# Matrix-memory numerators as three fp32r products in the first layer, and the second layer's attention keys split at other places

## The chip, the cores and the metric

The kernel runs on one core of a Trainium2 chip. The metric is the device time of one launch in microseconds. TensorE (PE) multiplies, VectorE (DVE) and ScalarE (ACT) do element-wise work, GpSimd (POOL) a little more, and SyncE (SP) issues nearly all DMAs. Each engine works through its own instructions in order and waits on semaphores that the others raise.

## What is computed

Two layers over 256 latent tokens and 256 context tokens, width 1024, all in float32. A layer is a feed-forward block, a token mixer, and a second feed-forward block; each ends in a residual and a layer norm. The context is dropped after the second layer's mixer. The two parts of the mixer that matter here, cut from the reference:

```
# matrix memory (mLSTM), 4 heads, forwards and backwards over the tokens, first context then latent
s   = einsum('bhtd,bhsd->bhts', qc, kc) * exp(d_log - m_t[..., None])
num = w_inter[..., None] * einsum('bhtd,bhde->bhte', qc, C) + einsum('bhts,bhse->bhte', s, vc)
den = w_inter * einsum('bhtd,bhd->bht', qc, n) + sum(s, axis=-1)
h_out = num / maximum(abs(den), exp(-m_t))[..., None]

# differential attention, 4 heads, two query and key halves of 64 each
s = einsum('bhjqd,bhjkd->bhjqk', q, k) * (DA_HALF ** -0.5)
p = softmax(s, axis=-1)
w = p[:, :, 0] - lam * p[:, :, 1]
o = einsum('bhqk,bhkd->bhqd', w, v)
```

## The kernel before

All activations of both streams stay on chip; token tiles are 128 wide, so there are four (`TT`): two of context, two of latent. Weights stream in as chunks of 1024 x 128 numbers. Every chunk is split into a high part, rounded to fp32r (a coarser float32 type), and a low part, the rest: ScalarE writes `w_hi`, VectorE `w_lo` (`split`, `ahead`), four chunks ahead of TensorE. A product is then three fp32r matmuls, high by high, high by low and low by high (L1080 to L1082). A chunk of eight weight tiles is 24 such matmuls.

`proj_order` writes out by hand the order of the mixer's first part. TensorE, ScalarE and VectorE all walk through this list, each doing its own share of a step; `evacuation_order` alters it slightly for the last two. After the projections for queries, keys and values come the four heads of the matrix memory. A head has the steps `ml_s` (scores of four key tiles: TensorE multiplies, ScalarE makes decay factors `xt` by exponentials, VectorE multiplies both into the weights `pw` and masks the diagonal), two filler chunks of other projections, `ml_n` 0 and 1 (numerators of token tiles 0 and 1), a third filler, `ml_h` 0 (transposition), `ml_n` 2, `ml_h` 1, `ml_n` 3, a fourth filler, `ml_h` 2 and 3, and a fifth filler. The fillers use two PSUM banks in turn, so a filler needs the one before the last evacuated. In the second layer only the latent tiles 2 and 3 have numerators.

The scores are made in one pass over all 512 tokens instead of chunks of 64, so a numerator of token tile t is a sum over its key tiles (`KEYS`), forwards `n = 0` and backwards `n = 1`:

```
for n, w in enumerate("fb"):
    keys = KEYS[w, t]
    for s in keys:
        m = pe.matmul(ps[NUMERATOR[t % 2][n]][:, 0:257], pw[:, n, s, t * P:(t + 1) * P], vaug[:, s, head, :],
```

`pw` are the weights and `vaug` the values with a column of ones behind them, which gives the denominator as column 257. Both are plain float32. TensorE waits until all eight pieces of `pw` of the head are there (`pw_ready`). The queries and keys of these scores are split into high and low parts by `ml_high` and `ml_low`.

The mixer's second part, gates and attention, has its own list (`gate_order`). In the second layer there are eight attention units, two query tiles for each of four heads, one for every two pairs of chunks. `scores` multiplies queries with keys and makes softmax weights on VectorE and ScalarE, `turn` transposes the weights on TensorE and copies them on ScalarE, `outputs` multiplies them with the values. Between them stand the chunks of the gates: `gs`, `gm` (eight tiles, a tanh on ScalarE) and `sc` (four tiles), `ml` (eight tiles), whose sums VectorE takes. The queries and keys of heads 1 to 3 are split inside this list (`head_parts`): `q_high` and `k_high` on ScalarE, `q_low` and `k_low` on VectorE. The keys of even and odd heads have two buffers, `ks_even` and `ks_odd`.

## Time and profile before

| | us |
|---|---|
| median of three timed runs | 2361.49 (2361.27 to 2366.37) |
| profiled execution, its own time | 2363.27 |
| its span, first to last instruction | 2361.5 |
| TensorE busy | 2331.1 (99%) |
| VectorE busy | 1640.1 (69%) |
| ScalarE busy | 1018.4 (43%) |

The span lacks what lies around the instructions of an execution, some 1.8 us here. The granted clock of TensorE shows 9 (90% or more of full speed) in all 40 slices of the page, so it is at the upper of its two levels, 2.4 GHz. A busy TensorE is no proof that nothing can be won: the page counts time in which a matmul is under way, and matmuls overlap each other, so the distance between starts tells what one costs. A matmul on plain float32 operands appears as two records.

### The profile page before, as it was taken

Reading aid. Unit: us, or ns where it says so; the run is one execution under the profiler, and the core shown is the slowest. Engines: PE = TensorE matmul, PEld = TensorE weight load, DVE = VectorE, ACT = ScalarE, POOL = GpSimd, SP = SyncE. Lnnn points to the kernel's source line nnn. Section 1 sums busy time; section 2 is a strip of 40 time slices with the busy share of each in tenths; the row PEclk is TensorE's granted clock in tenths of the full one; section 3 lists DMA queues with packets and bytes.
Section 4 is the critical chain, followed back from the end, with each engine's and each line's share of the span. In section 5 each row is a group of like instructions: output and inputs, shape, how many; then the busy total and the mean of one; then the engine's idle time right before and its main releaser. Section 6 shows DMA issues by size and latency. Waiting matters only on the chain.

```text
span 2361.5 us, 35457 instructions
## 1 busy us (share of the span) xinstructions
PE 2331.1 (99%) x12846; PEld 2024.7 (86%) x12846; DVE 1640.1 (69%) x2735; ACT 1018.4 (43%) x1725; POOL 195.6 (8%) x186
## 2 busy tenths in 40 slices
PE   8999999999999999999999999999999999999998
PEld 5788889888888888898888898888898898999997
DVE  6998577456657655669885368887665767778876
ACT  5423224434447544363222264322245457656554
POOL 2111000000000000021110000111000000001220
PEclk9999999999999999999999999999999999999999
DMA  8787475232222332338783328775534434556654
GB/s 276 238 250 243 122 213 149 81 98 72 72 63 81 90 85 72 112 90 249 236 245 115 96 76 252 236 234 180 177 110 121 112 107 113 148 142 197 190 162 140
DMA packets 540056, 356.87 MB, mean 151 GB/s; under 512 B 15206, under 2 KB 490896, under 8 KB 539920
## 3 DMA queue, kind: packets, MB, share of 16 engines
q1 hardware_dynamic: 538472, 354.70, 51.2%
q8 instruction: 83, 1.36, 0.2%
q10 hardware_dynamic: 1448, 0.38, 0.1%
q14 instruction: 53, 0.43, 0.1%
HBM read 337.20 MB, written 17.83 MB: 150 GB/s over the span
## 4 chain that ended last, share of the span: by engine, by line
PE 90%; DVE 4%; issue 2%; DMA 1%; ACT 1%; SPq 1%; POOL 0%; DVEq 0%; ACTq 0%; POOLq 0%
PE ps L1080 24%; PE ps L1082 24%; PE ps L1081 24%; PE ps L1446 2%; PE ps L1378 2%; PE ps L1380 2%; PE ps L1379 2%; PE ps L1093 1%; DVE w_lo L2298 1%; PE ps L1172 1%; PE ps L1174 1%; PE ps L1173 1%; PE ps L1479 1%; DMA raw<-in_w_in 1%; PE ps L1095 1%
## 5 line engine op out<-in xcount | busy, mean ns | idle before, releaser
L2298 DVE TENSOR_TENSOR w_lo<-raw,w_hi 128x1024 fp32r<-128x1024 f32 (+3 forms) x430 | 501.6, 1167 | 439.6 <-ACT w_hi L1585 434.7
L1585 ACT ACTIVATE w_hi<-raw 128x1024 fp32r<-128x1024 f32 (+3 forms) x430 | 423.3, 985 | 846.2 <-PE ps L1082 665.8
L1080 PE MATMUL ps<-u_hi,w_hi 128*128 128x512 f32 (+2 forms) x2176 | 781.1, 359 | 1.6 <-DVE w_lo L2298 1.5
L1082 PE MATMUL ps<-u_hi,w_lo 128*128 128x512 f32 (+2 forms) x2176 | 773.1, 355 | 0.0
L1081 PE MATMUL ps<-u_lo,w_hi 128*128 128x512 f32 (+2 forms) x2176 | 772.8, 355 | 0.0
L1080 PEld LDWEIGHTS ps<-u_hi,w_hi 128*128 128x128 f32 x2176 | 411.1, 189 | 60.4 <-issue 2.1
L1082 PEld LDWEIGHTS ps<-u_hi,w_lo 128*128 128x128 f32 x2176 | 410.9, 189 | 58.2
L1081 PEld LDWEIGHTS ps<-u_lo,w_hi 128*128 128x128 f32 x2176 | 411.3, 189 | 55.3
L2716 DVE SCALAR_TENSOR_TENSOR ada_acc<-ada_in_up,cs,ada_acc 128x512 f32<-128x512 f32 x378 | 275.5, 791 | 0.5 <-DMA ada_in_up<-in_w_ada 0.5
L1080 PE MATMUL ps<-g,w_hi 128*128 128x512 f32 (+1 forms) x572 | 206.8, 362 | 0.0
L1082 PE MATMUL ps<-g,w_lo 128*128 128x512 f32 (+1 forms) x572 | 204.0, 357 | 0.0
L1081 PE MATMUL ps<-g,w_hi 128*128 128x512 f32 (+1 forms) x572 | 203.9, 357 | 0.0
L2230 POOL TENSOR_TENSOR fold<-fold 128x512 f32<-128x512 f32 x64 | 85.2, 1331 | 883.3 <-DMA fold<-fold_out 880.8
L1769 ACT ACTIVATE g<-scr 128x512 f32 (+1 forms) x66 | 41.8, 633 | 201.6 <-DVE scr L2626 201.6
L1080 PEld LDWEIGHTS ps<-g,w_hi 128*128 128x128 f32 x572 | 108.1, 189 | 16.7 <-DVE w_lo L2298 0.5
L1081 PEld LDWEIGHTS ps<-g,w_hi 128*128 128x128 f32 x572 | 108.1, 189 | 16.2 <-issue 0.7
L1082 PEld LDWEIGHTS ps<-g,w_lo 128*128 128x128 f32 x572 | 108.0, 189 | 15.6
L2298 DVE TENSOR_TENSOR w_lo<-h,w_hi 128x1024 fp32r<-128x1024 f32 (+2 forms) x66 | 71.6, 1087 | 26.5 <-ACT w_hi L1585 26.2
L2208 POOL TENSOR_TENSOR scr<-h 128x256 f32<-128x256 f32 x3 | 5.8, 1940 | 985.8 <-DVE h L2506 985.8
L1585 ACT ACTIVATE w_hi<-h 128x1024 fp32r<-128x1024 f32 (+2 forms) x66 | 61.9, 941 | 35.9 <-PE ps L1082 25.6
L1379 PE MATMUL ps<-w_hi,u_lo 128*128 128x512 f32 x192 | 74.8, 389 | 0.0
L1378 PE MATMUL ps<-w_hi,u_hi 128*128 128x512 f32 x192 | 74.8, 389 | 0.0
(365 smaller groups left out, 3593.8 us busy)
## 6 DMA issues: line engine op xcount, KB each, us to landing
raw<-in_ffn_up SPq DMA_DIRECT2D x150, 512.0 KB, 4.6
raw<-in_w_in SPq DMA_DIRECT2D x132, 512.0 KB, 3.7
ada_in_up<-in_w_ada SPq DMA_DIRECT2D x108, 512.0 KB, 4.5
raw<-in_ffn_down SPq DMA_DIRECT2D x67, 384.0 KB, 3.3
fold_out<-ada_acc SPq DMA_DIRECT2D x32, 512.0 KB, 3.3
fold<-fold_out SPq DMA_DIRECT2D x32, 512.0 KB, 5.4
raw<-in_ffn_down SPq DMA_DIRECT2D x42, 320.0 KB, 3.1
h<-in_ffn_up SPq DMA_DIRECT2D x22, 512.0 KB, 4.6
```

What stands on the lines that cost most here:

```text
L1080: pe.matmul(ps[bank][:, cols_of], wh, a_hi, start=a, stop=False)
L1081: pe.matmul(ps[bank][:, cols_of], wh, a_lo, start=False, stop=False)
L1082: m = pe.matmul(ps[bank][:, cols_of], wl, a_hi, start=False, stop=b)
L1378: pe.matmul(ps[t][:, :], u_hi[:, k, own], wh, start=(k == 0), stop=False)
L1379: pe.matmul(ps[t][:, :], u_lo[:, k, own], wh, start=False, stop=False)
L1380: m = pe.matmul(ps[t][:, :], u_hi[:, k, own], wl, start=False, stop=(k == KD - 1))
L1446: m = pe.matmul(ps[NUMERATOR[t % 2][n]][:, 0:257], pw[:, n, s, t * P:(t + 1) * P], vaug[:, s, head, :], start=(s == keys[0]), stop=(s == k ...
L1585: act.activation(hi, whole, ACT.Copy).then_inc(hi_done, 1)
L1769: act.activation(g_hi[:, 2 * i + q // 2, t0:TOK], scr[2 + q // 2][:, t0:TOK], ACT.Copy).then_inc(g_hi_done, 1)
L2230: pool.tensor_tensor(fold[:, 0:n, :], fold[:, 0:n, :], fold[:, n:2 * n, :], ALU.add).then_inc(fold_half, 1)
L2298: dve.tensor_tensor(lo, whole, hi.bitcast(F32), ALU.subtract).then_inc(lo_done, 1)
L2716: dve.scalar_tensor_tensor(ada_acc[:, s, :], w, by, ada_acc[:, s, :], ALU.mult, ALU.add).then_inc(ada_mul, 1)
```

## The change

In the first layer (`layer < DEPTH - 1`) each numerator product becomes three fp32r products. ScalarE copies the values of a head rounded into `vaug_hi` (step `ml_v`) and, after the four scores, the eight pieces of weights into free places (`pw_hi`, step `ml_p`); VectorE subtracts and writes the low parts over the originals (`vaug_low`, `pw_low`). Two semaphores count these pieces, nine a head: `pv_high` and `pv_split`. TensorE waits for five of nine before tiles 0 and 1, and for nine before 2 and 3. The values get a 258th column of zeros. In the second layer's attention list, the high part of the keys moves behind the low part of the queries, the low part of the keys behind the output step, and the first turn with the second scores behind one `sc` chunk.

```
-    order = list(order)
+    order = [step for step in order if layer < DEPTH - 1 or step[0] not in ("ml_v", "ml_p")]
...
-            steps = {0: ("q_high", head), 1: ("q_low", head), 2: ("k_high", head), 3: ("k_low", head)}
-            if p - first in steps:
-                return [steps[p - first]]
+            parts[first] = [("q_high", head)]
+            parts[first + 1] = [("q_low", head), ("k_high", head)]
+            parts[first + 2] = [("k_low", head)]
...
-        if p % every == 0 and v:
-            order += [("turn", v - 1), ("scores", v)]
+        opening = [("turn", v - 1), ("scores", v)] if p % every == 0 and v else []
+        late = every == 2 and v == 1
+        if not late:
+            order += opening
...
         order.append(("sc", p) if p < KD else ("ml", p - KD))
-        if every == 2:
+        if late:
+            order += opening
+        if every == 2 and p % 4 < 2:
             order += head_parts(layer, p)
         if p % every == 0 and (v or every == 1):
             order.append(("outputs", v - 1) if v else ("scores", 0))
-        if every == 1:
+        if every == 1 or p % 4 > 1:
             order += head_parts(layer, p)
...
+    def pw_hi(n, s, b, e):
+
+        if n == 0 and s == 0:
+            return ada_round[:, b:e]
+        if n == 0:
+            return pw_low[:, 0, TT - s, b - s * P:e - s * P]
+        if s == 0:
+            return pw_low[:, 1, 3, b - SEG:e - SEG] if b >= SEG else pw_low[:, 1, 2, b:e]
+        if s == 1:
+            return low_round[:, b:e]
+        return pw_low[:, 1, 2, b - P:e - P] if s == 2 else pw_b3[:, b - SEG:e - SEG]
...
-            pe.wait_ge(pw_ready, 8 * (u + 1))
+            if layer < DEPTH - 1:
+                pe.wait_ge(pv_split, 9 * u + 5 if t < 2 else 9 * (u + 1))
+            else:
+                pe.wait_ge(pw_ready, 8 * (u + 1))
...
+                    rounded = pw_hi(n, s, t * P, (t + 1) * P)
+                    pe.matmul(out[:, 0:258], rounded, vaug_hi[:, s, :], start=begin, stop=False)
+                    pe.matmul(out[:, 0:258], rounded, vaug_low[:, s, head, :], start=False, stop=False)
+                    m = pe.matmul(out[:, 0:258], pw_low[:, n, s, own], vaug_hi[:, s, :], start=False, stop=end)
...
+        def ml_values(layer, head):
+
+            act.wait_ge(evac_dve, BASES[layer, "proj"][2] + PLANS[layer]["mv", 7][3] + 1)
+            if head:
+                act.wait_ge(num_ready, nth_out(layer, head - 1, TT - 1) + 1)
+            act.activation(vaug_hi[:, :, :], vaug[:, :, head, :], ACT.Copy).then_inc(pv_high, 1)
+
+        def ml_weights(layer, head):
+
+            act.wait_ge(s_ready, TT * (HEADS * layer + head + 1))
+            for s in range(TT):
+                for n in range(2):
+                    act.wait_ge(pw_ready, 8 * (HEADS * layer + head) + 2 * s + n + 1)
+                    for b, e in segments(s, n, t0_of(layer))[0]:
+                        m = act.activation(pw_hi(n, s, b, e), pw[:, n, s, b:e], ACT.Copy)
+                    m.then_inc(pv_high, 1)
...
+        def ml_values(layer, head):
+
+            dve.wait_ge(pv_high, 9 * (HEADS * layer + head) + 1)
+            dve.tensor_tensor(vaug_low[:, :, head, :], vaug[:, :, head, :], vaug_hi[:, :, :].bitcast(F32), ALU.subtract
+                              ).then_inc(pv_split, 1)
+
+        def ml_weights(layer, head):
+
+            for s in range(TT):
+                for n in range(2):
+                    dve.wait_ge(pv_high, 9 * (HEADS * layer + head) + 2 * s + n + 2)
+                    for b, e in segments(s, n, t0_of(layer))[0]:
+                        m = dve.tensor_tensor(pw_low[:, n, s, b:e], pw[:, n, s, b:e], pw_hi(n, s, b, e).bitcast(F32),
+                                              ALU.subtract)
+                    m.then_inc(pv_split, 1)
```

Where the new steps stand in `proj_order`: the values of head 0 ahead of its scores, those of a later head behind `qk_low` of that head, the weights behind the four scores. On TensorE the first two numerators of head 0 stand between two filler chunks; L1080 to L1082 (L1101 to L1103 after) are fillers. Before:

```order
L1080 MATMUL ps<-u_hi,w_hi 128x512
L1081 MATMUL ps<-u_lo,w_hi 128x512
L1082 MATMUL ps<-u_hi,w_lo 128x512
L1446 MATMUL ps<-vaug,pw 128x257 x6
L1080 MATMUL ps<-u_hi,w_hi 128x512
```

After (the block has eighteen such rows):

```order
L1102 MATMUL ps<-u_lo,w_hi 128x512
L1103 MATMUL ps<-u_hi,w_lo 128x512
L1477 MATMUL ps<-vaug_hi,ada_round 128x258
L1478 MATMUL ps<-vaug_low,ada_round 128x258
L1479 MATMUL ps<-vaug_hi,pw_low 128x258
L1477 MATMUL ps<-vaug_hi,pw_low 128x258
L1478 MATMUL ps<-vaug_low,pw_low 128x258
L1479 MATMUL ps<-vaug_hi,pw_low 128x258
L1477 MATMUL ps<-vaug_hi,low_round 128x258
L1478 MATMUL ps<-vaug_low,low_round 128x258
L1479 MATMUL ps<-vaug_hi,pw_low 128x258
L1477 MATMUL ps<-vaug_hi,ada_round 128x258
```

Six plain products became eighteen with other operands, at the same place.

On ScalarE at the start of head 0, `xt<-ps,nam` is the first score exponential and `scr_78<-ps,cols` the last evacuation ahead of it. Before:

```order
L1585 ACTIVATE w_hi<-raw 128x1024
L1881 ACTIVATE scr_78<-ps,cols 128x512
L1921 ACTIVATE xt<-ps,nam 128x128
L1923 ACTIVATE xt<-xt 128x128
L1927 ACTIVATE xt<-ps,am 128x384
```

After:

```order
L1617 ACTIVATE w_hi<-raw 128x1024
L1913 ACTIVATE scr_78<-ps,cols 128x512
L1988 ACTIVATE vaug_hi<-vaug 128x1032
L1953 ACTIVATE xt<-ps,nam 128x128
L1955 ACTIVATE xt<-xt 128x128
L1959 ACTIVATE xt<-ps,am 128x384
```

The fourth row from below is the new copy of the values; the rest stands there before as well. Behind the last exponential of head 0, `w_hi` is the high part of a weight chunk and `dqk<-ps,cols` the evacuation of the first filler. Before:

```order
L1927 ACTIVATE xt<-ps,am 128x128
L1585 ACTIVATE w_hi<-raw 128x1024
L1881 ACTIVATE dqk<-ps,cols 128x512
L1585 ACTIVATE w_hi<-raw 128x1024 x2
L1845 ACTIVATE ysc_hi<-scr_80 128x512
L1960 ACTIVATE qk_hi<-qt 128x512
```

After:

```order
L1959 ACTIVATE xt<-ps,am 128x128
L1997 ACTIVATE ada_round<-pw 128x512
L1997 ACTIVATE pw_low<-pw 128x128
L1997 ACTIVATE pw_low<-pw 128x256
L1997 ACTIVATE pw_low<-pw 128x384
L1997 ACTIVATE low_round<-pw 128x512
L1997 ACTIVATE pw_low<-pw 128x256
L1997 ACTIVATE pw_low<-pw 128x128 x2
L1997 ACTIVATE pw_b_111<-pw 128x256
L1617 ACTIVATE w_hi<-raw 128x1024
L1913 ACTIVATE dqk<-ps,cols 128x512
```

Nine copies now stand ahead of the split and the evacuation.

On ScalarE in the second layer's attention, unit 0 and 1: `wgt_t` is the copy of the turned weights, `ks_odd` the high part of head 1's keys, `junk` the output step. Before:

```order
L1585 ACTIVATE w_hi<-h 128x512
L1585 ACTIVATE w_hi<-raw 128x1024
L2062 ACTIVATE scr_80<-ps,cols 128x256
L2012 ACTIVATE wgt_t<-ps 128x512
L2001 ACTIVATE scr_78,att<-ps,att 128x512
L2001 ACTIVATE scr_79,att<-ps,att 128x512
L1585 ACTIVATE w_hi<-raw 128x512
L1992 ACTIVATE ks_odd<-dqk 64x512 x2
L2019 ACTIVATE junk,ssq<-oda 128x128
```

After:

```order
L1617 ACTIVATE w_hi<-h 128x512
L2041 ACTIVATE ks_odd<-dqk 64x512 x2
L1617 ACTIVATE w_hi<-raw 128x1024
L2111 ACTIVATE scr_80<-ps,cols 128x256
L1617 ACTIVATE w_hi<-raw 128x512
L2061 ACTIVATE wgt_t<-ps 128x512
L2050 ACTIVATE scr_78,att<-ps,att 128x512
L2050 ACTIVATE scr_79,att<-ps,att 128x512
L2068 ACTIVATE junk,ssq<-oda 128x128
```

The keys moved ahead of the 1024-column split, and the 512-column split ahead of the copy of the weights. On VectorE a little later, `oda` is the output step and `ks_odd` the low part of the same keys. Before:

```order
L3060 TENSOR_SCALAR oda<-ps,att 128x128
L2298 TENSOR_TENSOR w_lo<-h,w_hi 128x1024
L3107 SCALAR_TENSOR_TENSOR zp_138<-scr_81,ps 128x256
L2298 TENSOR_TENSOR w_lo<-h,w_hi 128x512
L3029 TENSOR_TENSOR ks_odd<-dqk,ks_odd 64x512 x2
L2298 TENSOR_TENSOR w_lo<-raw,w_hi 128x1024
```

After:

```order
L3128 TENSOR_SCALAR oda<-ps,att 128x128
L3097 TENSOR_TENSOR ks_odd<-dqk,ks_odd 64x512 x2
L2349 TENSOR_TENSOR w_lo<-h,w_hi 128x1024
L3175 SCALAR_TENSOR_TENSOR zp_142<-scr_81,ps 128x256
L2349 TENSOR_TENSOR w_lo<-h,w_hi 128x512
L2349 TENSOR_TENSOR w_lo<-raw,w_hi 128x1024
```

The keys moved ahead of two splits and one sum (`zp`).

## Rows read from the trace of the kernel before

**Rows 1.** Page, parts 1 and 4: engines' busy time; ended-last chain by engine.

```profile
PE 2331.1 (99%) x12846; PEld 2024.7 (86%) x12846; DVE 1640.1 (69%) x2735; ACT 1018.4 (43%) x1725; POOL 195.6 (8%) x186
...
PE 90%; DVE 4%; issue 2%; DMA 1%; ACT 1%; SPq 1%; POOL 0%; DVEq 0%; ACTq 0%; POOLq 0%
```

**Rows 2.** Windows, head 0: us; busy PE, PEld, DVE, ACT, POOL; clock; DMA.

```profile
542.40:582.00 39.60, 39.60 (x183) 32.84 (x182) 24.15 (x59) 16.82 (x36) 0.00 (x0) 1.00 0.25 67
```

**Rows 3.** Timeline, PE, head 0: start us, us, engine, line, operation, count [idle].

```profile
555.99 2.76 PE L1446 MATMUL ps<-vaug,pw 128*128 128x257 f32 x12
...
564.25 3.20 PE L1446 MATMUL ps<-vaug,pw 128*128 128x257 f32 x14
567.28 0.38 PE L1432 MATMUL ps<-con,hs 128*128 128x128 f32 x2
```

**Rows 4.** Timeline, PE, last up-projection: first and last of 36 records.

```profile
2199.72 0.29 PE L1082 MATMUL ps<-u_hi,w_lo 128*128 128x258 f32 x1
...
2203.95 0.28 PE L1081 MATMUL ps<-u_lo,w_hi 128*128 128x258 f32 x1
```

**Rows 5.** Timeline, ACT, first layer, head 0.

```profile
544.08 0.36 ACT L1921 ACTIVATE xt<-ps,nam 128x128 f32<-128x128 f32 x1
...
551.96 1.05 ACT L1585 ACTIVATE w_hi<-raw 128x1024 fp32r<-128x1024 f32 x1
552.91 0.67 ACT L1881 ACTIVATE dqk<-ps,cols 128x512 f32<-128x512 f32 x1
...
567.88 0.61 ACT L1960 ACTIVATE qk_hi<-qt 128x512 fp32r<-128x512 f32 x1
```

**Rows 6.** Timeline, DVE, first layer, head 0.

```profile
545.28 0.69 DVE L2974 TENSOR_TENSOR pw<-xt,ps 128x512 f32<-128x512 f32 x1 [0.42 <-PE ps L1423]
...
552.55 0.29 DVE L2978 TENSOR_TENSOR pw<-pw,con 128x128 f32<-128x128 f32 x1
553.04 1.23 DVE L2298 TENSOR_TENSOR w_lo<-raw,w_hi 128x1024 fp32r<-128x1024 f32 x1 [0.20 <-ACT w_hi L1585]
...
578.46 0.68 DVE L3010 TENSOR_TENSOR qt_low<-qt,qk_hi 128x512 fp32r<-128x512 f32 x1
```

**Rows 7.** Timeline, PE, second layer's attention.

```profile
2006.68 0.66 PE L1470 MATMUL ps<-con,scr 128*128 128x128 f32 x4 [0.91 <-DVE scr L3053]
...
2009.52 1.06 PE L1479 MATMUL ps<-dav,wgt_t 128*128 128x128 f32 x8
...
2017.61 0.60 PE L1470 MATMUL ps<-con,scr 128*128 128x128 f32 x4
2020.41 0.47 PE L1462 MATMUL ps<-ks_odd,qs 128*128 128x512 f32 x1 [2.20 <-DVE ks_odd L3029]
...
2044.49 0.47 PE L1462 MATMUL ps<-ks_even,qs 128*128 128x512 f32 x1 [2.07 <-DVE ks_even L3029]
...
2072.85 0.47 PE L1462 MATMUL ps<-ks_odd,qs 128*128 128x512 f32 x1 [0.60 <-DVE ks_odd L3029]
...
2086.24 0.60 PE L1470 MATMUL ps<-con,scr 128*128 128x128 f32 x4
2086.60 0.48 PE L1462 MATMUL ps<-ks_odd,qs 128*128 128x512 f32 x1
```

**Rows 8.** Timeline, ACT, second layer's attention, heads 0 and 1.

```profile
2006.77 0.46 ACT L2062 ACTIVATE scr<-ps,cols 128x256 f32<-128x256 f32 x1
2007.37 0.60 ACT L2012 ACTIVATE wgt_t<-ps 128x512 f32<-128x512 f32 x1
...
2012.74 0.62 ACT L1585 ACTIVATE w_hi<-raw 128x512 fp32r<-128x512 f32 x1
2013.26 1.26 ACT L1992 ACTIVATE ks_odd<-dqk 64x512 fp32r<-64x512 f32 x2
```

**Rows 9.** Timeline, DVE, second layer's attention, heads 0 and 1.

```profile
2014.93 0.34 DVE L3060 TENSOR_SCALAR oda<-ps,att 128x128 f32<-128x128 f32 x1
...
2018.88 1.39 DVE L3029 TENSOR_TENSOR ks_odd<-dqk,ks_odd 64x512 fp32r<-64x512 f32 x2
```

More of the change, by code:

```diff
@@ L485, in build @@
     yml_lo = at("yml_lo", [P, 8, TOK], F32R, region + 32 * KB)
-    vaug = at("vaug", [P, TT, HEADS, 257], F32, region + 16 * KB)
+    vaug = at("vaug", [P, TT, HEADS, 258], F32, region + 16 * KB)
+    vaug_low = at("vaug_low", [P, TT, HEADS, 258], F32R, region + 16 * KB)
+    vaug_hi = at("vaug_hi", [P, TT, 258], F32R, 1152 + 3 * KB)
+    pw_b3 = at("pw_b3", [P, SEG], F32R, 1152 + 2 * KB)
     neg_g = at("neg_g", [P, TOK], F32R, region + 32 * KB + KB // 2)
@@ L1439, in ml_numerator @@
             u = HEADS * layer + head
-            pe.wait_ge(pw_ready, 8 * (u + 1))
+            if layer < DEPTH - 1:
+                pe.wait_ge(pv_split, 9 * u + 5 if t < 2 else 9 * (u + 1))
+            else:
+                pe.wait_ge(pw_ready, 8 * (u + 1))
             if t > first + 1:
                 pe.wait_ge(hsum_ready, nth_out(layer, head, t) - 1)
+            own = slice(t * P, (t + 1) * P)
             for n, w in enumerate("fb"):
                 keys = KEYS[w, t]
+                out = ps[NUMERATOR[t % 2][n]]
                 for s in keys:
-                    m = pe.matmul(ps[NUMERATOR[t % 2][n]][:, 0:257], pw[:, n, s, t * P:(t + 1) * P], vaug[:, s, head, :],
-                                  start=(s == keys[0]), stop=(s == keys[-1]))
+                    begin, end = s == keys[0], s == keys[-1]
+                    if layer == DEPTH - 1:
+                        m = pe.matmul(out[:, 0:257], pw[:, n, s, own], vaug[:, s, head, 0:257], start=begin, stop=end)
+                        continue
+                    rounded = pw_hi(n, s, t * P, (t + 1) * P)
+                    pe.matmul(out[:, 0:258], rounded, vaug_hi[:, s, :], start=begin, stop=False)
+                    pe.matmul(out[:, 0:258], rounded, vaug_low[:, s, head, :], start=False, stop=False)
+                    m = pe.matmul(out[:, 0:258], pw_low[:, n, s, own], vaug_hi[:, s, :], start=False, stop=end)
             m.then_inc(num_ready, 1)
@@ L2080, in mixer @@
                     ml_scores(layer, *step[1:])
+                elif step[0] in ("ml_v", "ml_p"):
+                    (ml_values if step[0] == "ml_v" else ml_weights)(layer, step[1])
                 elif step[0] == "qk_high":
@@ L2926, in gates @@
                 dve.memset(vaug[:, :, :, 256:257], 1.0)
+                dve.memset(vaug[:, :, :, 257:258], 0.0)
                 dve.wait_ge(gate_act, 5 * layer + 1)
@@ L3148, in mixer @@
                     gates(layer, step[1])
+                elif step[0] in ("ml_v", "ml_p"):
+                    (ml_values if step[0] == "ml_v" else ml_weights)(layer, step[1])
                 elif step[0] == "qk_low":
```

6 lines of the change are left out of this document (4 added, 2 removed).

## The prediction

> **What bounds the kernel now.** I read the page first. TensorE is busy for 2331.1 us of the 2361.5 us span, and the chain that ended last runs on it for 90% [rows 1]. So only two things can move the time: fewer TensorE nanoseconds, or less TensorE idling. Next I read the stretch of the first layer's matrix memory. A head takes 39.60 us there, TensorE has no idle in it, VectorE is busy for 24.15 us and ScalarE for 16.82 us [rows 2]. What is taken from TensorE here comes off the end, and the other two engines have room on the average; whether they have it at the right moment must be read from the order of their work. Last I read TensorE's order of time in the second layer's attention. There it idles before three score products, each time for keys from VectorE (2.20, 2.07 and 0.60 us), and 0.91 us before the first turn of weights [rows 7]. These waits are what the second part of the change can win.
>
> **Numerators: what goes and what comes.** A head has 20 products of one weight tile with one value tile (1+2+3+4 forward, 2+1+4+3 backward), so four heads have 80. Each plain f32 product leaves two records: the first two numerator blocks of six and seven products show 12 and 14. From the start of the block of 14 to the next operation it is 567.28 - 564.25 = 3.03 us, 0.2164 us a record, 0.433 us a product [rows 3]. In place of each stand three fp32r products of 258 columns. The trace has that shape in the last up-projection: 35 spacings from the start at 2199.72 to that at 2203.95, 0.1209 us each [rows 4], each with its own weight load, as in the new code. Three cost 0.363 us. The gain is 80 x (0.433 - 0.363) = **5.6 us**, 1.4 us a head, all on TensorE's path. The two extra columns (257 to 258, and one memset of a column) are in the 0.1209.
>
> The Trainium skill, "FP8 and Floating Point Precision", section TensorE Precision Notes, counts a true fp32 product as four passes through the array. The rows agree for the plain product (two records of 0.2164 us each) but not for the split one, which is dearer than half a record [rows 3, 4]. By passes alone the change would drop one of four; that is the fourth rival below.
>
> **Numerators: the new work ahead of them.** Each head adds nine ScalarE copies and nine VectorE subtractions of weights (2560 columns on each engine; one piece is cut in two, so nine instructions give eight signals) and one of each for the values (1032 columns). A 512-column copy takes 0.61 us and a 1024-column one 1.05 us [rows 5]; a 512-column subtraction takes 0.68 us, a 1024-column one 1.23 us, and 128 columns 0.29 us [rows 6], which puts 256 columns near 0.42 and 384 near 0.55. For the values I take the 1024-column rows. Neighbours overlap by 0.1 us (551.96 + 1.05 against 552.91 [rows 5]). The nine copies then take some 3.1 us; with the values each engine gets 4 to 5 us a head; added to 24.15 and 16.82 of 39.60 us it fits on the average. The question is the first wait: the numerators of tiles 0 and 1 need the values and the first four weight pieces.
>
> In heads 1 to 3 the value pieces are made after the last numerators of the head before, where VectorE waits anyway. In head 0's time the weights are complete at 552.84 (last mask, 552.55 + 0.29) and the numerators start at 555.99 [rows 3, 6], a margin of 3.15 us; ScalarE is done with the scores at 551.96. VectorE's four subtractions (512; 128 and 256; 384; 512 columns) sum to 0.68 + 0.29 + 0.42 + 0.55 + 0.68 = 2.62 us at full records and to some 2.3 us with the overlap. ScalarE's copies, some 0.4 us ahead, are not late. So the signal comes at 555.1 to 555.5, plus 0.14 us of handing over (a VectorE end at 2018.88 + 1.39 = 2020.27 released TensorE at 2020.41 [rows 7, 9]): earlier than 555.99. **No wait**, with 0.4 to 0.7 us to spare.
>
> In head 0 the value copy stands between the last gate evacuation and the first score exponential, which begins at 544.08 [rows 5]. It delays ScalarE by 1.05 - 0.1 us, and VectorE must subtract the values (1.23 us) before its first weights, which began at 545.28 [rows 6]. Both chains move by about 1.07 us, the signal to 556.17, TensorE's start to 556.3: **0.3 us lost**, between 0 and 0.7.
>
> Queued behind the new copies on ScalarE are the split of one weight chunk (1.05 us) and the evacuation of the first filler chunk (0.67 us [rows 5]), which the third filler's bank waits for. They end at 551.96 + 3.1 + 1.6 = 556.7 (head 0: 557.7), and TensorE, with the shorter block, wants the bank at 555.99 + 18 x 0.121 = 558.2. Covered by 1.5 and 0.5 us. On VectorE one chunk's low part follows, wanted four chunks later; then the normalisers, some 0.5 us later than now, while their transposes stand a whole chunk further on. The second-half wait (all nine signals) is met at about 557 and needed at 564.25 [rows 3]. These cost nothing.
>
> **Keys sooner.** For heads 1 to 3 in the second layer the high part of the keys now follows the low part of the queries, and the low part comes right behind the output step, ahead of the next gate chunk. How much a wait really cost is read by comparing turn and scores: undisturbed, scores begin 0.36 us after the turn (2086.24 to 2086.60); in head 1 it was 2.80 us (2017.61 to 2020.41) [rows 7]. So 2.44 us were lost, 0.24 more than the idle record says. Adding the same 0.24 to 2.07 and 0.60 gives 2.31 and 0.84. Sum **5.6 us**.
>
> Will the keys be in time? In head 1 VectorE's output step ends at 2014.93 + 0.34; the low keys (1.39 us) then end at 2016.7 [rows 9], while scores want them at 2017.61 + 0.36 = 2018.0. Margin 1.3 us. In head 2 the same replay, with everything 2.4 us earlier, puts the keys at 2038.1 and the wish at 2039.7; head 3 has a whole pair of chunks more. VectorE's next low part of weights, now behind the keys, still lands before the chunk that uses it, four chunks on.
>
> **The first turn.** The second score product and the first turn of weights move behind one four-tile chunk (12 x 0.121 = 1.45 us), so the turn finds its weights, ready at 2006.6, without the 0.91 us. But that chunk stood between the scores and the first output product, and it no longer does. ScalarE must copy the turned weights first, and ahead of that copy (2007.37, 0.60 us) now stand two things that stood behind it: the high keys (1.26 us) and the chunk's 512-column split (0.62 us) [rows 8]. The copy moves to about 2007.1 + 1.2 + 0.5 = 2008.8 and ends at 2009.4, the output product starts at 2009.55; now it starts at 2009.52 [rows 7]. The turn's wait is only handed on: **0**, bounds -0.5 to +1.
>
> **Sum.** 5.6 - 0.3 + 5.6 + 0 = 10.9 us. The profiled execution took 2363.27 us, its span 2361.5 and 1.8 us around it; that execution would become 2352.4. The three timed runs have their median at 2361.49, so the same 10.9 us give **2350.6 us**, 0.46% less. A measurement here can tell about 0.2% (4.7 us) from no change.
>
> **Rivals.**
> 1. *The first numerator wait opens in every head.* For it: the spare is only 0.4 to 0.7 us. Against: both replays with full records stay below 555.99. If copies and subtractions take turns rather than overlap, the signal is about 1.5 us later, TensorE loses about 1 us in four heads: gain 6.9, 2354.6 us.
> 2. *The attention stops somewhere else.* ScalarE and VectorE are in order and now hold the keys ahead of the splits and tanh that free TensorE's banks. If half of the 5.6 us comes back as waits for outputs or banks, and the first output loses the 0.5 us: 2353.9 us.
> 3. *Slower: ScalarE's queue before the third filler.* If its nine copies ran late enough, the evacuation behind them would stop TensorE for lack of a bank, in each head. Spare 1.5 us, gain 1.4 us a head plus 5.6 us elsewhere, that is 2.8 us a head: it turns to a loss from 4.3 us of lateness a head, more than the 3.1 us that all copies cost. At 6 us of lateness the loss is 4 x 4.5 - 11 = 7, 2368 us. The nearest rows (0.61 us for 512 columns) speak against it.
> 4. *Cheaper products.* If a split product cost what half an f32 record does (0.108 us), the gain would be 80 x 0.108 = 8.7 us and the time 2347.5 us. Against it stands 0.1209 us in 35 spacings [rows 4]. It is what the four-pass rule of the Trainium skill, named above, comes to.
>
> **How the numbers follow.** Forecast (9.5 to 12 us gained) 0.78; rival 1 0.08; rival 2 0.09; rival 3 0.02; rival 4 0.03. Range 2349.0 to 2355.0: from the forecast with no wait in head 0 and the first turn fully won, to rivals 1 and 2, with some room. Rivals 1 and 2 at their worst together (8 us of gain lost) reach "no change", as would half of what I add up going unseen. Faster by over 0.2% (below 2356.8) 0.90, within 0.2% 0.08, slower 0.02.
>
> **What would show it.** Right: numerator records of 258 columns 0.121 us apart, blocks of 18 and 21 records taking 2.18 and 2.54 us; a TensorE wait of 0.2 to 0.5 us before head 0's first numerator and none in heads 1 to 3; no waits for keys in the second layer, about 1 us of wait at its first output product. Wrong: spacing near 0.11 or above 0.13; waits for low weight pieces in all four heads; new TensorE waits for weights' copies or banks in the attention.

## The result, and the profile after

The changed kernel takes 2349.39 us (median of four runs, 2348.82 to 2350.72), the kernel before 2361.89 us (median of four). The ratio is 0.9944 with a 95% interval of 0.9931 to 0.9957, so the change is faster by 0.43 to 0.69%. The forecast was 2350.6 us and a gain of 10.9; the medians give 12.5, and the ratio, taken of 2361.5, gives 2348.3, just under the low end of the range (2349.0). One execution of the kernel before, at 2366.37 us, weighs on that ratio, but the repetition below gives nearly the same (0.9945, or 2348.5 us). The direction was right, and so were the products and waits that the prediction counted. The gain was larger than the sum: the term for the keys was sized too low, because something that follows a long wait had no place in it. The rest of this document shows that, and what else adds to the difference.

The profiled execution of the changed kernel took 2349.06 us, its span 2347.3. Its page, parts 1 and 4, against [rows 1]:

```profile
PE 2324.3 (99%) x12926; PEld 2023.3 (86%) x12926; DVE 1652.0 (70%) x2777; ACT 1033.1 (44%) x1765; POOL 199.0 (8%) x186
...
PE 91%; DVE 3%; issue 2%; ACT 2%; DMA 1%; SPq 1%; POOL 0%; DVEq 0%; ACTq 0%; POOLq 0%
```

VectorE has 11.9 us more to do and ScalarE 14.7, TensorE 6.8 less. Heads 0 and 1 of the first layer's matrix memory in the view by windows (columns as in [rows 2]):

```profile
540.31:578.65 38.34, 38.34 (x203) 32.37 (x203) 29.42 (x70) 21.61 (x47) 0.00 (x0) 1.00 0.25 70
578.65:616.80 38.15, 38.15 (x203) 32.49 (x202) 28.41 (x69) 20.65 (x46) 0.00 (x0) 1.00 0.26 70
```

A head was 39.60 us long. Head 1 is 1.45 us shorter, head 0 only 1.26, and the two helpers still have idle time. TensorE's timeline around the numerators, head 0 and then head 1, against [rows 3]:

```profile
554.01 0.39 PE L1477 MATMUL ps<-vaug_hi,ada_round 128*128 128x258 f32 x1
554.24 0.28 PE L1478 MATMUL ps<-vaug_low,ada_round 128*128 128x258 f32 x1
554.36 0.28 PE L1479 MATMUL ps<-vaug_hi,pw_low 128*128 128x258 f32 x1
...
556.27 0.40 PE L1101 MATMUL ps<-u_hi,w_hi 128*128 128x512 f32 x1
...
592.21 0.28 PE L1477 MATMUL ps<-vaug_hi,ada_round 128*128 128x258 f32 x1
...
594.37 0.39 PE L1101 MATMUL ps<-u_hi,w_hi 128*128 128x512 f32 x1
```

Head 1's block of 18 products takes 594.37 - 592.21 = 2.16 us, 0.120 us each. Head 0's takes 2.26, and its first product starts late: it waited for the signal. VectorE's timeline shows from whom (the values, then two groups of weight pieces):

```profile
543.04 1.24 DVE L3060 TENSOR_TENSOR vaug_low<-vaug,vaug_hi 128x1032 fp32r<-128x1032 f32 x1 [0.30 <-ACT vaug_hi L1988]
...
553.27 0.69 DVE L3069 TENSOR_TENSOR pw_low<-pw,low_round 128x512 fp32r<-128x512 f32 x1
...
554.61 0.42 DVE L3069 TENSOR_TENSOR pw_low<-pw,pw_b 128x256 fp32r<-128x256 f32 x1
```

The fifth piece ends at 553.27 + 0.69 = 553.96 us, and TensorE begins at 554.01; the ninth ends at 555.03. In heads 1 to 3 the fifth piece is there 0.8 to 0.9 us before TensorE starts.

TensorE's longest waits in the whole execution, by what it waited for (total us, how often, longest):

```profile
PE ps L1032 <- DMA x_in<-in_x: 9.7, 1, 9.7
PE ps L1511 <- ACT wgt_t L2061: 1.0, 1, 1.0
PE ps L1089 <- POOL fold L2284: 0.8, 1, 0.8
...
PE ps L1101 <- DVE w_lo L2349: 0.7, 2, 0.4
```

No wait for keys is left. The second line is new: it is the wait at the first output product of the second layer's attention. Its timeline, against [rows 7]:

```profile
1998.24 0.60 PE L1502 MATMUL ps<-con,scr 128*128 128x128 f32 x4
...
2000.76 1.16 PE L1511 MATMUL ps<-dav,wgt_t 128*128 128x128 f32 x8 [0.99 <-ACT wgt_t L2061]
...
2008.95 0.60 PE L1502 MATMUL ps<-con,scr 128*128 128x128 f32 x4
2009.31 0.48 PE L1494 MATMUL ps<-ks_odd,qs 128*128 128x512 f32 x1
```

The first turn no longer waits, the first output waits 0.99 us instead, and head 1's scores follow their turn by 0.36 us, the undisturbed distance.

### The profile page after: what moved, and what is told of

Its sections match the earlier page's. It is cut to its first block, busy times and chain, and to the rows that moved or that the text cites. A ratio compares the mean times of both kernels' runs of the same rounds, so it can differ in the third digit from the quotient of the medians.

```text
span 2347.3 us, 35706 instructions
## 1 busy us (share of the span) xinstructions
PE 2324.3 (99%) x12926; PEld 2023.3 (86%) x12926; DVE 1652.0 (70%) x2777; ACT 1033.1 (44%) x1765; POOL 199.0 (8%) x186
## 4 chain that ended last, share of the span: by engine, by line
PE 91%; DVE 3%; issue 2%; ACT 2%; DMA 1%; SPq 1%; POOL 0%; DVEq 0%; ACTq 0%; POOLq 0%
PE ps L1101 25%; PE ps L1103 25%; PE ps L1102 25%; PE ps L1399 2%; PE ps L1400 2%; PE ps L1401 2%; PE ps L1114 1%; PE ps L1474 1%; PE ps L1193 1%; PE ps L1195 1%; PE ps L1194 1%; DVE w_lo L2349 1%; PE ps L1511 1%; PE ps L1116 1%; DMA raw<-in_w_in 0%
## 5 line engine op out<-in xcount | busy, mean ns | idle before, releaser
L2349 DVE TENSOR_TENSOR w_lo<-raw,w_hi 128x1024 fp32r<-128x1024 f32 (+3 forms) x430 | 496.4, 1155 | 434.8 <-ACT w_hi L1617 430.8
L1101 PE MATMUL ps<-u_hi,w_hi 128*128 128x512 f32 (+2 forms) x2176 | 779.5, 358 | 0.9 <-DVE w_lo L2349 0.7
L1103 PE MATMUL ps<-u_hi,w_lo 128*128 128x512 f32 (+2 forms) x2176 | 773.0, 355 | 0.0
L1101 PEld LDWEIGHTS ps<-u_hi,w_hi 128*128 128x128 f32 x2176 | 411.1, 189 | 59.3 <-issue 1.2
L1103 PEld LDWEIGHTS ps<-u_hi,w_lo 128*128 128x128 f32 x2176 | 410.9, 189 | 58.1
L1101 PE MATMUL ps<-g,w_hi 128*128 128x512 f32 (+1 forms) x572 | 206.8, 361 | 0.0
L1103 PE MATMUL ps<-g,w_lo 128*128 128x512 f32 (+1 forms) x572 | 204.0, 357 | 0.0
L1101 PEld LDWEIGHTS ps<-g,w_hi 128*128 128x128 f32 x572 | 108.1, 189 | 16.8 <-DVE w_lo L2349 0.5
L1103 PEld LDWEIGHTS ps<-g,w_lo 128*128 128x128 f32 x572 | 108.0, 189 | 15.4
```

Of the source, the lines that this page charges most:

```text
L1101: pe.matmul(ps[bank][:, cols_of], wh, a_hi, start=a, stop=False)
L1103: m = pe.matmul(ps[bank][:, cols_of], wl, a_hi, start=False, stop=b)
L2349: dve.tensor_tensor(lo, whole, hi.bitcast(F32), ALU.subtract).then_inc(lo_done, 1)
```

## Where the time went, stretch by stretch

For the table, the starts of the same matmuls in two traces are subtracted; what the difference grows by between two places was won there. It shows the gain against the first trace of the changed kernel, for four traces of the kernel before (the one shown ahead of the prediction and three of the runs below), in us.

| stretch (us in the changed kernel) | predicted | shown trace | before_again | before_3 | before_4 |
|---|---|---|---|---|---|
| to 545, untouched | 0 | 2.12 | 2.97 | 1.15 | 0.24 |
| first layer's matrix memory, 545 to 700 | 5.3 | 5.62 | 5.61 | 5.61 | 5.61 |
| 700 to 1990, untouched | 0 | 1.08 | 0.56 | 0.50 | 0.88 |
| first turn and output, 1990 to 2003 | 0 | -0.16 | -0.15 | -0.16 | -0.16 |
| keys, 2003 to 2060 | 5.6 | 5.58 | 7.10 | 7.10 | 7.06 |
| behind them, untouched | 0 | -0.02 | 0.20 | 0.02 | 0.84 |

The numerators and the first turn repeat to 0.01 us. The keys have two values 1.5 us apart. The untouched stretches scatter. Those are the three things that the runs had to settle.

## The experiments

**The kernel before and the changed kernel again.** Nothing is edited.

> The kernel before once more, unchanged. The two profiled executions (before and after) differ by 14.2 us of span, of which 11.0 us lie in the stretches that the change touches and 3.2 us elsewhere: 0.86 us ahead of TensorE's first products on the staged conditioning, 1.26 us at one wait for a folded sum at about 107 us, and 1.2 us in waits for low weight pieces in the second layer's first projections at about 1780 us. Theory A (those 3.2 us are chance of one execution: the weights' DMAs land a little earlier or later): this execution shows other values at these three places, each anywhere between what the two traces show and up to 1 us beyond, while every wait for keys (2.2, 2.1, 0.6 us) comes back to within 0.2 us. Theory B (the change itself removes them): the three waits come back as before (2.1 us for the fold, 1.5 us in three waits for low weights, 0.6 us for the conditioning). Time 2361.9 us, 2361 to 2366, by both.

> The changed kernel once more, unchanged. Theory A: the profile shows again no wait for keys, 1.0 us before the first output product of the second layer's attention, about 0.3 us at the first numerator of head 0, and the three other places (conditioning, fold, low weights near 1775 us) with values of their own; time 2349.4 us. Theory B: the three places read as in the first trace of the changed kernel (0.8 us for the fold, 0.7 us for low weights, none for the conditioning); time 2349.4 us as well. The ratio to the kernel before 0.9945 to 0.9955 if the terms of the prediction (10.9 us) are all there is, 0.9938 to 0.9944 if the change gives 13 to 14 us.

Measured: 2362.62 us against 2362.19 for the other executions of the kernel before, and 2349.59 us for the changed kernel, ratio 0.9945 (0.9932 to 0.9959). The difference of 12.6 us stands. The fold's wait (TensorE waits at about 106 us for a sum that passes through POOL, a place the change does not touch) read 2.0 and 0.9 us, nearly as in the first pair (2.1 and 0.8), which spoke for theory B. Neither theory had foreseen the keys' 7.10 us in the new trace.

**The two halves.** The first kernel keeps the list of the second layer as it was before, the second keeps the plain numerators.

```
-            parts[first] = [("q_high", head)]
-            parts[first + 1] = [("q_low", head), ("k_high", head)]
-            parts[first + 2] = [("k_low", head)]
+            steps = {0: ("q_high", head), 1: ("q_low", head), 2: ("k_high", head), 3: ("k_low", head)}
...
-        opening = [("turn", v - 1), ("scores", v)] if p % every == 0 and v else []
-        late = every == 2 and v == 1
+        if p % every == 0 and v:
+            order += [("turn", v - 1), ("scores", v)]
...
```

That is the first (num_only); what is left out puts back the rest of the old list. The second (keys_only) has the same lines the other way round in the kernel before.

> The numerators as three fp32r products in the first layer alone; the second layer's attention list stays as in the kernel before. Theory A (the terms of the prediction, additive): gain 5.6 - 0.3 = 5.3 us, 2356.6 us; the key waits of 2.2, 2.1 and 0.6 us are there. Theory B (the first layer's change also shortens waits behind it): 6.5 to 8.5 us, 2353.4 to 2355.4.

> The second layer's attention list of the changed kernel alone; the numerators stay plain float32 products. Theory A: gain 5.5 us (2.44 + 2.31 + 0.84 from the keys, nothing from the first turn, whose 0.9 us come back as a wait of 1.0 us before the first output product), 2356.4 us. Theory B says the same of this kernel, since nothing ahead of the attention is altered; if it gains 6.5 us or more, the keys bring more than their three waits.

Measured: 2356.88 us for the numerators alone (ratio 0.9978, 0.9969 to 0.9987) and 2355.81 for the keys alone (0.9974, 0.9963 to 0.9984), against 2362.19. The gains are 5.3 and 6.4 us. The first is the predicted term, the second is 0.9 above its own, just under the 6.5 that the expectation had set as the mark for more than three waits. Each ratio is known to some 2 us only, so neither this excess nor the 0.9 us between the sum of the halves (11.7) and the whole (12.6) shows anything by itself. The spread told more: the eight runs with the keys sooner lie within 1.3 us, the eleven with the old key places within 6.4.

**What follows a key wait.** The trace before_3 shows what the one ahead of the prediction did not. TensorE's timeline at head 1's scores:

```profile
2018.86 0.47 PE L1462 MATMUL ps<-ks_odd,qs 128*128 128x512 f32 x1 [2.20 <-DVE ks_odd L3029]
...
2020.09 0.42 PE L1080 MATMUL ps<-ysc_hi,w_hi 128*128 128x256 f32 x1
2020.30 0.42 PE L1081 MATMUL ps<-ysc_lo,w_hi 128*128 128x256 f32 x1
...
2023.83 0.28 PE L1081 MATMUL ps<-u_lo,w_hi 128*128 128x256 f32 x1
2023.94 0.28 PE L1082 MATMUL ps<-u_hi,w_lo 128*128 128x256 f32 x1
```

The view by windows over the same place (us, TensorE busy, granted clock, DMA):

```profile
2016.70:2018.80 2.10, 0.00 (x0) 1.00 0.55 128
2018.80:2019.70 0.90, 0.84 (x4) 0.93 1.15 343
2019.70:2023.00 3.30, 3.30 (x16) 0.50 0.81 215
2023.00:2023.40 0.40, 0.40 (x6) 1.00 0.30 85
```

After the idle 2.20 us and the first scores the granted clock falls to half, from 2.4 to 1.2 GHz. The 256-column products stand 0.21 us apart (2020.09 to 2020.30) instead of 0.11 to 0.12 (2023.83 to 2023.94). Some 1.5 us are lost after the wait is over. The trace ahead of the prediction has the same wait of 2.20 us, and behind it the clock stays up:

```profile
2020.40:2021.40 1.00, 0.99 (x4) 1.00 1.15 344
2021.40:2025.40 4.00, 4.00 (x35) 1.00 0.58 157
```

The Trainium skill, "TensorE: Matmul & The Clock Gate", Part 1, says that the throttled clock (1.2 GHz) is the default state and that activity of the engine releases it to 2.4 GHz. The trace agrees with the two levels (0.50 and 1.00).

Mean granted clocks by execution agree with this. Of 66 executions of the kernel before (those of the runs from before_again to one_product), 22 show 0.999 with a median of 2361.26 us, 42 show 0.998 with 2362.85, and two 0.997 with 2365.08. All nine executions of the changed kernel show 0.999, and so do all eight with the keys alone; of the eleven with the numerators alone one does. The mean is only a rough count of the falls: in every trace the clock is at half again for the last 4 to 7 us, behind TensorE's last product, and two of the four executions of one_product, which has no key wait, show 0.998 as well.

**Waits of chosen length.** In the changed kernel VectorE makes the low keys of heads 1 and 2 again and again, so that they come late by an amount that can be set (r = 2, 3, 4 repeats).

```
+            for _ in range(r if layer == DEPTH - 1 and head in (1, 2) else 0):
+                for j, own in enumerate(HALF_ROWS):
+                    link(dve.tensor_tensor(keys_of(head, j)[HALF_ROWS[1 - j], :], dqk[own, 4 + head, :],
+                                           keys_of(head, j)[own, :].bitcast(F32), ALU.subtract))
```

> The changed kernel with VectorE making the low part of the keys of heads 1 and 2 three times instead of once (the same numbers again, each repeat 1.4 to 1.5 us). The keys had 1.3 and 1.4 us to spare, so TensorE now waits about 1.5 to 1.7 us before the score products of each of these two heads. Every wait costs 0.24 us more than it reads (the prediction's reading), so both theories give 2349.5 + 2 x 1.8 = 2353.1 us. Theory C (a wait of about 2 us lets TensorE's clock fall to 1.2 GHz for some 3.4 us afterwards in some executions, 1.6 us dearer each time): below that length no fall, a granted clock of 0.999 in all runs and a scatter like the changed kernel's, 1 us. Theory D (the clock has nothing to do with the wait): the same here.

> The same with four times instead of once: two waits of some 3.0 to 3.2 us. Theory D: 2349.5 + 2 x 3.4 = 2356.3 us, a scatter of 1 us, granted clock 0.999. Theory C: the clock falls after one or both waits in most executions, as it did after 2.20 us before head 1's scores in two of the three traces with such waits: 1.0 to 3.5 us more, 2357.3 to 2359.8, granted clock 0.998 or 0.997, and the trace shows 0.43 us between 256-column pairs instead of 0.24 behind a wait.

> The same with five times: two waits of some 4.4 to 4.7 us. Theory D: 2349.5 + 2 x 4.8 = 2359.1 us, granted clock 0.998 or 0.999. Theory C: the clock falls after both waits in nearly all executions: 3 to 4 us more, 2362 to 2363, granted clock 0.997.

Measured: 2354.74 us (2352.43 to 2357.14), 2357.73 (2356.11 to 2359.49) and 2362.56 (2360.24 to 2365.32). TensorE's longest key waits in the three traces: one line from the first (2.05 us to two digits), one from the second, two from the third.

```profile
PE ps L1494 <- DVE ks_even L3101: 2.0, 1, 2.0
```

```profile
PE ps L1494 <- DVE ks_odd L3101: 2.8, 1, 2.8
```

```profile
PE ps L1494 <- DVE ks_odd L3101: 4.2, 1, 4.2
PE ps L1494 <- DVE ks_even L3101: 3.7, 1, 3.7
```

The windows of the third behind its first wait:

```profile
2009.80:2014.00 4.20, 0.00 (x0) 1.00 0.00 0
2014.00:2014.80 0.80, 0.80 (x4) 1.00 0.00 0
2014.80:2018.00 3.20, 3.20 (x16) 0.53 0.58 151
2018.00:2018.50 0.50, 0.50 (x5) 0.60 1.08 323
2018.50:2020.00 1.50, 1.50 (x15) 1.00 1.01 271
```

The table has TensorE's waits for keys of over 1 us in all traces, and the three longest for the fold, with how often the clock fell to half behind them:

| wait, us | fell in so many traces |
|---|---|
| 1.35 | 0 of 1 |
| 1.86 to 2.11 (keys of head 2, the fold) | 1 of 10 |
| 2.20 (head 1) | 4 of 6 |
| 2.29 | 0 of 1 |
| 2.80, 3.73, 4.23 | 3 of 3 |

The one in the second line is a fold wait of 1.98 us (before_again). Behind eight other waits of 1.06 to 1.52 us, for other things, the clock did not fall either. The first expectation was missed by 1.6 us: the second wait came out at 2.05 us instead of 1.5, and three of its six executions show 0.998 and a median 2 us higher than the other three. The second and third fell where theory C put them; theory D's 2356.3 and 2359.1 are 1.4 and 3.5 us too low. By the starts of the same matmuls, each of the six key waits in these three traces cost its idle time and 0.22 to 0.25 us more, and where the clock fell a further 1.5 us. That happened in some executions behind waits of about 2 us, and in all three cases seen at 2.80 us and above. What decides between two executions with the same 2.20 us, the runs don't show.

**The shorter first wait undone.**

```
-                pe.wait_ge(pv_split, 9 * u + 5 if t < 2 else 9 * (u + 1))
+                pe.wait_ge(pv_split, 9 * (u + 1))
```

> The changed kernel, but every numerator waits for all nine pieces of its head (the shorter first wait undone). In the trace of the changed kernel the last of the nine subtractions ends at 555.03, 592.34, 630.59 and 668.62 us and TensorE starts the first numerators at 554.01, 592.21, 630.36 and 668.49; with 0.14 us of handing over the four heads would lose 1.16 + 0.27 + 0.37 + 0.27 = 2.1 us, less some 0.15 that head 0 waits already. Theory 'the signal decides': 2349.6 + 1.9 = 2351.5 us, with four waits of these sizes on TensorE for low pieces. Rival 'VectorE catches up while TensorE waits, and the third filler's low part is late in its place': 2352.5 us or more. Rival 'the shorter wait is worth nothing': 2349.6.

Measured: 2351.65 us (ratio 0.9956, 0.9943 to 0.997), 2.1 more than the changed kernel. That one ran on another chip, where the kernel before took 2362.19 us instead of the 2361.80 here; on this chip the five executions (2350.81 to 2353.19) lie above all ten of the next two kernels (up to 2349.46). In its trace the four heads lose 1.07, 0.29, 0.39 and 0.27 us against after_again, 2.02 in all, where 1.01, 0.27, 0.37 and 0.27 were expected. The page of waits lists only the first, since the others are short:

```profile
PE ps L1477 <- DVE pw_low L3069: 1.1, 1, 1.1
```

So the signal decides, and the five-of-nine wait is worth over a third of the numerators' gain.

**The first turn back in its old place, and the keys' high part behind the copy.**

```
-        late = every == 2 and v == 1
+        late = False
```

That is early_turn; khigh_later is:

```
-            parts[first + 1] = [("q_low", head), ("k_high", head)]
+            parts[first + 1] = [("q_low", head)] + [("k_high", head)] * (head > 1)
-            order += opening
+            order += opening[:1] + [("k_high", 1)] * len(opening[:1]) + opening[1:]
```

> The changed kernel, but the first turn of weights and the second scores stand ahead of the four-tile chunk again, as in the kernel before; the keys stay sooner. Theory 'handed on' (the prediction's zero for the first turn): the wait of 0.9 us before the turn comes back, the 1.0 us before the first output product go away, and the time is that of the changed kernel within 0.3 us, 2349.3 to 2349.9. Rival 'the later turn wins its 0.9 us': 2350.5. Rival 'the later turn costs': 2348.6.

> The changed kernel, but the high part of head 1's keys (1.26 us on ScalarE) stands behind the copy of the first turned weights instead of ahead of it. If that copy is late because of what stands ahead of it on ScalarE, the wait of 1.0 us before the first output product shrinks to 0.1 us or less and the time falls by 0.9 us to 2348.7; the low part of the keys, which starts at 2006.5 in the changed kernel's trace, finds its input some 5 us old and is not delayed. Rival (the copy waits for TensorE's turn, not for ScalarE): no change, 2349.6.

Measured: 2349.04 and 2348.43 us (ratios 0.9944, 0.993 to 0.9957, and 0.9943, 0.9929 to 0.9957). With the early turn the 0.9 us stand before the turn again, and the stretch is 0.15 us shorter than in the changed kernel: the later turn by itself wins nothing. The median lies 0.3 us under the expected 2349.3 to 2349.9, between the two theories; the trace decides. With the high keys behind it, in khigh_later, ScalarE's copy comes earlier:

```profile
1998.59 0.58 ACT L2061 ACTIVATE wgt_t<-ps 128x512 f32<-128x512 f32 x1
1999.07 1.26 ACT L2041 ACTIVATE ks_odd<-dqk 64x512 fp32r<-64x512 f32 x2
```

and TensorE goes from the scores into the output product without a wait (1999.00 to 1999.23, in the changed kernel 1999.38 to 2000.76):

```profile
1999.00 0.39 PE L1495 MATMUL ps<-ks_even,qs 128*128 128x512 f32 x1
1999.23 0.94 PE L1511 MATMUL ps<-dav,wgt_t 128*128 128x128 f32 x6
```

The trace gains 1.15 us there, the medians, taken on two chips, 1.2. This kernel has the lowest median of all that leave nothing out; the ratios alone (0.9943 against 0.9944 for early_turn and 0.9945 for the changed kernel) could not tell them apart.

**The same products in the second layer.**

```
-    order = [step for step in order if layer < DEPTH - 1 or step[0] not in ("ml_v", "ml_p")]
+    order = list(order)
...
-            order[s3], order[s3 + 1] = order[s3 + 1], order[s3]
+            order[s3:s3 + 3] = [order[s3 + 2], order[s3], order[s3 + 1]]
...
-            if layer < DEPTH - 1:
+            if True:
...
-                    if layer == DEPTH - 1:
+                    if False:
```

The second pair of lines keeps the first filler's evacuation ahead of the last score, as it was.

> The changed kernel with the three fp32r products in the second layer as well (7 + 7 = 14 products a head there, 56 in all). By the products alone it gains 56 x (0.433 - 0.363) = 3.9 us: 2345.7. But there the weights of head 0 are complete at 1867.1 us and TensorE starts the numerators at 1868.0, since two filler chunks of 256 columns last only 5.8 us; nine copies and nine subtractions (0.3 to 0.45 us each) end some 2.5 to 3.5 us after the last mask, and all nine are needed for the first numerator. Theory 'cover decides': each head waits 1.8 to 2.8 us, four heads 7 to 11 us, less 3.9: 3 to 7 us slower than the changed kernel, 2352.5 to 2356.5. If the waits lower the clock besides, more.

Measured: 2351.89 us (ratio 0.9957, 0.9943 to 0.9971), 2.3 us slower than the changed kernel, just under the expected 3 to 7. TensorE's waits in the second layer's matrix memory:

```profile
PE ps L1477 <- DVE pw_low L3069: 3.8, 4, 1.5
PE ps L1101 <- ACT dqk L1913: 0.9, 1, 0.9
PE ps L1453 <- DVE hs L3054: 0.8, 1, 0.8
```

The waits sum to 5.5 us where the products give 3.9. They were over-sized (1.8 to 2.8 us a head expected for the low pieces, at most 1.5 measured), but cover decides: the splitting costs TensorE more than the cheaper products give.

**One product of three.** The two products with the low parts are left out of the first layer's numerators; all splits stay.

```
-                    pe.matmul(out[:, 0:258], rounded, vaug_hi[:, s, :], start=begin, stop=False)
-                    pe.matmul(out[:, 0:258], rounded, vaug_low[:, s, head, :], start=False, stop=False)
-                    m = pe.matmul(out[:, 0:258], pw_low[:, n, s, own], vaug_hi[:, s, :], start=False, stop=end)
+                    m = pe.matmul(out[:, 0:258], rounded, vaug_hi[:, s, :], start=begin, stop=end)
```

> The changed kernel with only the first of the three products of each numerator in the first layer (rounded weights by rounded values; the two products with the low parts are left out, all splits stay). 160 products fewer. If each costs its spacing of 0.1209 us and ScalarE and VectorE keep their spare, 19.3 us: 2330.2 us. If the third filler's bank or the low parts of the weights come late in the shorter heads (the prediction's third rival, with 0.5 to 1.5 us of spare left by its working and 12 x 0.121 = 1.45 us taken from the first block), up to 1 us a head comes back: 2334. If the products cost half an f32 record (0.108 us), 17.3 us: 2332.2, with no new wait.

Measured: 2336.5 us, 13.1 less than the changed kernel, of 19.3 at the most, and 2.5 above the slower case that was expected. In the trace heads 2 and 3 gain 4.6 and 4.8 us (40 x 0.12 = 4.8), heads 0 and 1 only 2.2 and 3.0; another 1.2 us is lost again near 1780 us. What comes late there are VectorE's normalisers (`hs`, the numerators over their denominators) and the third filler's bank:

```profile
PE ps L1453 <- DVE hs L3052: 2.6, 2, 1.3
PE ps L1101 <- ACT dqk L1911: 0.5, 1, 0.5
```

So the spare that the prediction worked out for the third filler was about right: with 1.45 us taken from the block the bank is 0.5 us late in head 0, where the prediction saw 0.5 us of spare, and in time in the others, where it saw 1.5. The larger loss, 1.3 us in heads 0 and 1, is at the normalisers, which the expectation had not named.

**The untouched stretches, once more.**

> The kernel before, a third trace. Open is some 0.8 us of the 12.6 us between the medians: the prediction's terms give 10.9, the fall of the clock behind key waits about 1 on the average. Two places that the change does not touch read high in both traces of the kernel before (the wait for the folded sum at about 106 us 2.1 and 2.0 us, the low weights at about 1786 us 0.9 and 1.0 us) and lower in the traces of the changed kernels. Theory A (chance of one execution): this trace reads between 0 and 2 us for the fold and 0.3 to 1.0 us for the low weights. Theory B (the kernel before has them by its own code or placement): 2.0 and 0.9 us again.

> The kernel before, a fourth trace, to the same end: by theory A the fold's wait and the low weights' wait scatter, by theory B they read 2.0 and 0.9 us again. A key wait of 2.20 us before head 1's scores and one of 2.08 before head 2's in any case; behind each the clock falls in some traces and not in others.

> The attention list of the changed kernel alone, a second trace. The first had a wait of 0.29 us for a decay factor and one of 0.57 us for normalised sums in the second layer's matrix memory, which no other trace shows, a fold wait of 0.8 us and low weights at 1786 us with 0.29 us. Theory A: other values here; theory B: the same.

> The numerators alone, a second trace. Key waits of 2.2, 2.1 and 0.6 us; the clock at 1.2 GHz for some 3.4 us behind one of the first two, or not. Theory A: a fold wait between 0 and 2 us (the first trace had 0.2); theory B: 0.2 again.

Measured, one execution each: 2363.28, 2363.54, 2356.56 and 2355.64 us. The fold's wait reads 1.9, 0.7, 1.1 and 1.1 us (longest of each), the low weights at 1786 us 0.3 us in all four; keys_2 waits 0.1 and 0.3 us for the decay factor and the sums, and num_2 shows no fall of the clock. For the low weights theory B falls. For the fold it falls as it was put (2.0 us again), but three of the four traces of the kernel before read 1.9 to 2.1 and none of another kernel more than 1.5, so that chance alone is not shown there. One thing repeats. Between 1770 and 1890 us the six traces with plain numerators in the first layer lose 0.57 to 1.37 us more than the changed kernel, at one or another wait (low weights, a decay factor, normalised sums). The ten traces with the three products, the changed kernel's own among them, differ by -0.11 to 0.26. In keys_only a weight chunk lands late. ScalarE's timeline there, first of the changed kernel and then of keys_only:

```profile
1854.65 1.06 ACT L1617 ACTIVATE w_hi<-raw 128x1024 fp32r<-128x1024 f32 x1 [2.24 <-DMA raw<-in_w_in]
```

```profile
1861.15 1.06 ACT L1589 ACTIVATE w_hi<-raw 128x1024 fp32r<-128x1024 f32 x1 [2.67 <-DMA raw<-in_w_in]
```

TensorE runs 6.1 us later in keys_only at that place, this copy 6.5 us, and the decay factors behind it on ScalarE come too late by the rest. Why the landing moves when the layer before gets shorter, no run tells. One_product, whose layer is shorter still, loses 1.2 us there again, so it isn't simply the shorter the better. This stays open.

## What held of the prediction, and the step that failed

The step that failed is in the part on the keys: "How much a wait really cost". It priced a wait at its idle time and 0.24 us, from one execution, and so put the three waits at 5.6 us. The runs showed 7.1 us in four of six traces, because behind head 1's wait TensorE's clock fell to half and a further 1.5 us were lost. Nothing in the prediction allowed for that; the other terms that it counted were off by 0.3 us at most.

- **Numerators, products.** Predicted 1.40 us a head, measured 1.46 in heads 1 to 3 on the average. The spacing is 0.120 us rather than 0.1209, which makes 20 x (0.433 - 0.360) = 1.46. The blocks of 21 read 2.6 us instead of 2.54, because the first product behind a plain transposition stands 0.21 us ahead of the second; from the transposition to the block it is as much less than before (0.13 instead of 0.22 us), so the sum stays. Rival 4 (0.108 us) is refuted by the spacing.
- **First numerator wait.** Predicted 0.3 us in head 0, none elsewhere; measured 1.24 instead of 1.46 us of gain in head 0, so 0.22 lost, and none in heads 1 to 3. The spare there is 0.7 to 0.8 us after 0.14 for handing over, against 0.4 to 0.7 worked out. Rivals 1 and 3 fall. Sum of the part: 5.6 measured, 5.3 predicted.
- **First turn.** Predicted 0 with a wait of about 1 us handed on; measured 0.99 us at that place and -0.16 in sum. Of the two things named as standing ahead of the copy, the high keys make the wait: in khigh_later they are gone from there, the 512-column split still stands ahead, and the wait is gone. The prediction's bound of -0.5 to +1 held, and the 1 us could be had.
- **Keys.** The waits went as predicted, 5.55 to 5.58 us where the clock held, and no new stop came up (rival 2 falls). The mis-sized term is this one: the price was read from an execution whose clock had not fallen. With a further 1.5 us in four of six traces the term is about 1 us more than predicted on the average, an estimate from these six.
- **Range.** Its low end had been built from the forecast with no wait in head 0 and the first turn won. A cost that varies from execution to execution in the kernel before had no place in it, nor had the 0.5 to 1.1 us of the untouched stretch from 700 to 1990 us. Executions of the kernel before whose clock reads 0.999 have 2361.26 us, 11.7 above the changed kernel's 2349.59; the fall makes up most of the other 0.9 us to the medians' 12.6, and the second stretch with the 0.3 us of the numerators most of 11.7 - 10.9. Added up, 5.6 for the numerators, 6.6 for the keys on the average, -0.2 for the first turn and 0.5 to 1.1 for the stretch from 700 to 1990 us are 12.5 to 13.1 us, against 12.6 measured. So nothing is left on the average for the stretch to 545 us. Why the stretch from 700 to 1990 us is shorter stays open.

## What to carry to other kernels

A TensorE wait of about 2 us can cost more than it reads, because the clock may be at half for the products behind it: look at several traces and at the granted clock behind the wait, not at one trace, before pricing such a wait, and take away the longest waits first. A float32 product split into three fp32r ones wins 0.073 us at 258 columns, and only as long as the splitting is hidden: behind two filler chunks of 512 columns it was, behind two of 256, and with all nine pieces needed for the first numerator, it cost more than it won. When a step is moved past a wait, look at what the in-order queue of the helper now holds ahead of the next thing that TensorE needs.

## What was not expected of the hardware

The granted clock fell to half after a TensorE wait as short as 1.98 us (the fold, in before_again). In the trace of before_3 it stayed there through 3.3 us of continuous matmuls, although TensorE had been busy without a gap for 10 us before its wait of 2.20 us and was again right after it. The same kernel shows this in some executions and not in others with a wait of the same 2.20 us.
